# Two transformer blocks on one core: projections by token in pairs of 512 moving columns, the first convolution tap on ScalarE, and the halves of the sigmoids folded away

## The chip, the cores and the metric

The kernel runs on one core of a Trainium2 chip. Its time is the device time of one execution in microseconds, the median of the runs. TensorE does matmuls and transposes, VectorE (DVE), ScalarE (ACT) and GpSimd (POOL) work elementwise, and SyncE (SP) starts the transfers of weights. All inputs and outputs are float32.

## The reference

One sequence of 256 tokens, 1024 wide, goes through two blocks. Only what the change touches stands here.

```python
# block 1
h = rmsnorm(x, norm_mix_g)
rq, rk, rv, rg, dq, dk, dv = split(h @ w_in)                 # 7 x 512 columns
ret_out  = silu(rg) * rmsnorm(retention(rq, rk, rv))
diff_out = rmsnorm(diff_attention(dq, dk, dv), g) * (1 - li)
x = x + concat(ret_out, diff_out) @ w_out
x = x + peer(rmsnorm(x, norm_ffn_g), ...)                    # 16384 experts, 8 heads x 16 chosen
x = rmsnorm(x, final_norm_g)
# block 2
h = rmsnorm(x, norm1)
a_q, a_k, a_v, beta, alpha, a_gate, b_f, b_i, b_q, b_gate, g_a, g_b = split(h @ w_in_2)
qkv = silu(causal_conv(concat(a_q, a_k, a_v), conv_a))       # 4 taps, 3072 channels
o_a = rmsnorm(gated_delta_rule(l2norm(q), l2norm(k), v, sigmoid(beta), ...)) * silu(a_gate)
o_b = rmsnorm(hgrn2(silu(b_q), f, b_i)) * sigmoid(b_gate)
mix = sigmoid(g_a) * (o_a @ w_branch_a) + sigmoid(g_b) * (o_b @ w_branch_b)
x = x + mix @ w_out_2
x = x + peer(rmsnorm(x, norm2), ...)
return rmsnorm(x, final_norm)
```

`peer` projects to queries, takes the top 16 of 128 x 128 keys per head, gathers a row of `u` and one of `v` for each chosen expert, and sums `gate * gelu(u . x) * v`.

## The kernel before

The program is written out engine by engine: `tensor_program`, `scalar_program`, `vector_program`, `gpsimd_program` and `sync_program` each issue their instructions in a fixed order, and wait on semaphores looked up by key (`on(("full", key))` for a PSUM bank that TensorE has filled, `on(("taken", key))` for one that has been read out). No scheduler changes this order. What an engine waits for holds up everything that stands behind it in its own program.

Four stages follow each other: the mixer of block 1 (0 to about 171 us), its experts (to about 832), the mixer of block 2 (to about 1336) and its experts (to the end). The expert stages gather 256 times 128 rows of 8 KB each by indirect DMAs that POOL issues; for each, DVE makes a dot product, ScalarE gelu and a diagonal, and TensorE weighs the row in (L605).

**Projections.** Every weight is split in two fp32r parts. SP loads blocks of 128 x 1024 floats into `ring`, a block is two pieces of 512. ScalarE copies a piece to its high part (L903, `parts<-ring`), and DVE (L1299) or POOL (L2141) subtracts it to get the low part; `by_pool` says which of them. There are `PARTS` = 6 slots for split pieces: the split of piece p waits until TensorE has used piece p - 6. The call `ahead(n)` in each program moves this on by n pieces, to six pieces beyond its position. So ScalarE's last split of `ahead(4)` in an item waits until TensorE has finished that very item. A product is three matmuls (`mm3`, L358 to L360): high x low, low x high, high x high; the features of x have a high part `xh` and a low part `xl` as well.

An item of 256 output columns takes four pieces, each with two of the eight 128-row chunks. `by_feature` holds the weights stationary and streams the 256 tokens; `by_token` holds a block of 128 tokens stationary and streams 256 weight columns, for both blocks of tokens into one PSUM bank. Either is 48 matmuls of 256 columns. By token go `rv`, `rg`, `dv` (two items each), `x1` (`w_out`, four), `ag`, `bi`, `bg`, `ga`, `gb` (four each), `yb` (four) and `x3` (`w_out2`, four): 38 items. `w_out` and `w_out2` are done in two halves, first chunks 0 to 3 for all columns, then 4 to 7, since the last features come late. After each item of the second half the sum is added to `xA` (L1371), and TensorE transposes it back (`turned`, L445), so that item 0 of the expert queries can begin.

**Banks.** `bank(key)` gives the eight PSUM banks in turn, skips those in `kept`, and waits for the last holder to be read out.

**The second mixer in order.** Twelve items of convolution channels (`conv`): DVE makes four taps a channel (`taps`, L1820 and L1823), ScalarE a tanh (`conv_tanh`, L1184), DVE silu from it (`conv_silu`, L1834 and L1836). Then item 0 of `ag`, twelve groups of transposes (L684) whose banks ScalarE (L914) and DVE (L1310) copy in turn, the other `ag` items with the broadcasts of gaps (L692), the unit norm, the delta rule with its inverse, and seven levels of the hgrn recurrence. Between these stand the `fillers`: `bf`, `bq`, `bi`, `ya`, `bg`, `ga`, `gb`. In the levels, DVE computes an exponent (`level_ex`, L1997), ScalarE its exponential (L1235), DVE the operands (`level_qk`, L2006), TensorE the products (L819), DVE takes them (`level_taken`, L2018). ScalarE's program for a level is: split four pieces, empty the item's bank, exponential. After level 6's exponential comes the one of the ends (L1266). Last are `yb`, the sum of both branches, and `x3`.

A sigmoid is computed as 0.5 + 0.5 tanh(z / 2): a tanh on ScalarE, a `tensor_scalar` on DVE, and a `tensor_tensor` with what it gates (`gated` L1483 to L1487, `conv_silu`, `finish`, L2092, L2103, L2104).

## Time and profile before

| | us |
|---|---|
| median of 3 runs | 2007.17 (2005.45 to 2007.4) |
| the profiled execution | 2005.91, its span 2004.1 |
| TensorE matmul busy | 1699.6 (85%) |
| DVE busy | 1329.5 (66%) |
| ScalarE busy | 922.0 (46%) |
| POOL busy | 838.7 (42%) |
| matmuls by token, 256 columns (three rows) | 1824, mean 286 to 291 ns each |
| matmuls by feature, 256 columns (three rows) | 2112, mean 284 to 311 ns each |

A matmul's row holds its whole passage through the array, and successive ones overlap; what it costs in a stream is the distance from one start to the next. In the rows below, "idle before" or the brackets at a row's end say how long the engine stood still before it and which instruction it waited for.

### The profile page before, as it was taken

What the parts mean: (1) busy time and instruction counts of PE and PEld (TensorE: products, weight loads), DVE (VectorE), ACT (ScalarE), POOL (GpSimd) and SP (SyncE); (2) the same over time, 40 slices, a digit from 0 to 9 for tenths busy, and PEclk for the clock granted to TensorE, in tenths of its full rate; (3) what the DMA queues carried; (4) which work ended last, traced back from release to release, by engine and by line L of the source; (5) the groups of instructions that cost most, each with busy time, mean ns of one, the idle gap of its engine ahead of it and who ended that gap; (6) DMA issues with size and microseconds to landing.
All of it is one profiled execution on the core that took longest, in us unless ns stands there. A gap on an engine that the chain in (4) does not pass through costs nothing.

```text
span 2004.1 us, 22628 instructions
## 1 busy us (share of the span) xinstructions
PE 1699.6 (85%) x7622; PEld 1042.9 (52%) x7622; DVE 1329.5 (66%) x2888; ACT 922.0 (46%) x2398; POOL 838.7 (42%) x764
## 2 busy tenths in 40 slices
PE   8987899877778878798899999988998777787777
PEld 7985444422322222498899989974444222232222
DVE  4567766766776664588847764467776767666654
ACT  5554545444544443464425444455444444444443
POOL 4334333333333333387616464553333333333331
PEclk9999999999999999999999999999999999999999
DMA  7447999999999999654303333569999999999996
GB/s 255 128 157 280 421 421 421 421 421 422 421 421 422 421 421 422 241 160 135 95 22 106 106 106 116 179 245 421 421 421 422 421 421 421 422 422 421 421 422 285
DMA packets 102052, 637.60 MB, mean 318 GB/s; under 512 B 11264, under 2 KB 12544, under 8 KB 36144
## 3 DMA queue, kind: packets, MB, share of 16 engines
q0 software_dynamic: 75216, 543.73, 65.4%
q1 hardware_dynamic: 26720, 92.43, 14.2%
q8 instruction: 60, 0.98, 0.2%
q14 instruction: 56, 0.46, 0.1%
HBM read 635.07 MB, written 1.05 MB: 317 GB/s over the span
## 4 chain that ended last, share of the span: by engine, by line
PE 37%; DMA 35%; DVE 15%; ACT 8%; issue 3%; POOL 1%; SPq 0%; DVEq 0%; ACTq 0%; POOLq 0%
DMA arena<-in_uv,arena 32%; PE pb L605 18%; PE pb L358 4%; PE pb L359 4%; PE pb L360 4%; ACT arena L1053 3%; DMA spare<-in_uv,arena 3%; DVE arena L1646 3%; PE pb L431 1%; DVE arena L1823 1%; PE pb L741 1%; DVE arena L1836 1%; PE pb L732 1%; ACT arena L1048 1%; POOL parts L2141 1%
## 5 line engine op out<-in xcount | busy, mean ns | idle before, releaser
L605 PE MATMUL pb<-arena 128*128 128x512 f32 x1848 | 914.3, 625 | 219.3 <-ACT arena L1053 218.2
L1646 DVE SCALAR_TENSOR_TENSOR arena<-arena,pb 128x1024 f32<-128x1024 f32 x462 | 563.4, 1220 | 372.4 <-DMA arena<-in_uv,arena 372.4
L2163 POOL DMA_INDIRECT arena<-in_uv,arena x462 | 438.3, 949 | 723.2 <-PE pb L605 680.6
L605 PEld LDWEIGHTS pb<-arena 128*128 128x128 f32 x1848 | 324.5, 193 | 776.0 <-ACT arena L1053 515.4
L2141 POOL TENSOR_TENSOR parts<-ring,parts 128x512 fp32r<-128x512 f32 x230 | 339.3, 1498 | 325.6 <-ACT parts L903 324.2
L1045 ACT ACTIVATE arena<-arena 128x1 f32<-128x1 f32 x512 | 103.3, 202 | 625.3 <-DVE arena L1646 572.0
L903 ACT ACTIVATE parts<-ring 128x512 fp32r<-128x512 f32 x328 | 197.6, 626 | 213.1 <-PE pb L360 188.7
L1053 ACT ACTIVATE arena<-cst,arena 128x128 f32<-128x128 f32 x512 | 205.5, 401 | 47.4 <-ACT arena L1048 0.4
L358 PE MATMUL pb<-xl,parts 128*128 128x256 f32 x704 | 218.7, 311 | 9.0 <-POOL parts L2141 4.7
L359 PE MATMUL pb<-xh,parts 128*128 128x256 f32 x704 | 200.0, 284 | 0.0
L360 PE MATMUL pb<-xh,parts 128*128 128x256 f32 x704 | 200.0, 284 | 0.0
L358 PE MATMUL pb<-parts,xh 128*128 128x256 f32 x608 | 176.8, 291 | 12.5 <-POOL parts L2141 4.9
L359 PE MATMUL pb<-parts,xl 128*128 128x256 f32 x608 | 174.0, 286 | 0.0
L360 PE MATMUL pb<-parts,xh 128*128 128x256 f32 x608 | 173.8, 286 | 0.0
L1048 ACT ACTIVATE arena<-arena 128x1 f32<-128x1 f32 x512 | 150.8, 294 | 18.8 <-ACT arena L1045 0.4
L358 PEld LDWEIGHTS pb<-xl,parts 128*128 128x128 f32 x704 | 135.9, 193 | 21.3 <-issue 15.0
L359 PEld LDWEIGHTS pb<-xh,parts 128*128 128x128 f32 x704 | 135.8, 193 | 9.7 <-issue 9.7
L360 PEld LDWEIGHTS pb<-xh,parts 128*128 128x128 f32 x704 | 135.6, 193 | 0.0
L1299 DVE TENSOR_TENSOR parts<-ring,parts 128x512 fp32r<-128x512 f32 x98 | 77.5, 804 | 74.7 <-ACT parts L903 74.3
L358 PEld LDWEIGHTS pb<-parts,xh 128*128 128x128 f32 x608 | 118.6, 195 | 13.6 <-POOL parts L2141 5.1
L605 PE MATMUL pb<-spare,arena 128*128 128x512 f32 x200 | 100.7, 627 | 23.3 <-ACT arena L1053 23.2
L359 PEld LDWEIGHTS pb<-parts,xl 128*128 128x128 f32 x608 | 118.6, 195 | 0.3 <-issue 0.2
(297 smaller groups left out, 1771.4 us busy)
## 6 DMA issues: line engine op xcount, KB each, us to landing
ring<-in_w_in SPq DMA_DIRECT2D x108, 512.0 KB, 3.6
ring<-in_wq SPq DMA_DIRECT2D x32, 512.0 KB, 5.1
ring<-in_w_out SPq DMA_DIRECT2D x16, 512.0 KB, 3.7
arena<-in_uv,arena POOLq DMA_INDIRECT x462, 20.2
ring<-in_wa SPq DMA_DIRECT2D x8, 512.0 KB, 3.4
ring<-in_wb SPq DMA_DIRECT2D x8, 512.0 KB, 3.6
arena<-in_sk POOLq DMA_DIRECT2D x2, 1024.0 KB, 7.1
arena<-in_tail POOLq DMA_DIRECT2D x1, 1280.0 KB, 11.2
```

Of the source, the lines that this page charges most:

```text
L358: pe.matmul(o, lh, rl, start=start, stop=False, skip_group_check=True)
L359: pe.matmul(o, ll, rh, start=False, stop=False, skip_group_check=True)
L360: return pe.matmul(o, lh, rh, start=False, stop=stop, skip_group_check=True)
L605: ins = pe.matmul(ys[hf][:, :], diags[:, k % 4, :], lands[k % LANDS][:, D + hf * 512:D + (hf + 1) * 512], start=k % (8 * K) == 0, stop=k % ...
L903: ac.activation(split(p)[0], raw(p), ACT.Copy).then_inc(*up("a_hi", ("hi", p)))
L1045: ac.activation(acted[:, k:k + 1], hidden[:, k:k + 1], ACT.Gelu).then_inc(*up("a_gelu", ("gelu", e, k)))
L1048: ac.activation(weight_of[:, k:k + 1], acted[:, k:k + 1], ACT.Copy, scale=gate[:, k:k + 1]).then_inc(*up("a_weight", ("weight", e, k)))
L1053: ac.activation(diags[:, k % 4, :], ident, ACT.Copy, scale=weight_of[:, k:k + 1]).then_inc(*up("a_diag", ("diag", e, k)))
L1299: ve.tensor_tensor(lo, raw(p), hi.bitcast(F32), ALU.subtract).then_inc(*up("v_lo", ("lo", p)))
L1646: ve.scalar_tensor_tensor(z, z, 1.0, xg[t], ALU.mult, ALU.mult, accum_out=hidden[:, k:k + 1]).then_inc(*up("v_dot", ("dot", e, k)))
L2141: gp.tensor_tensor(lo, raw(p), hi.bitcast(F32), ALU.subtract).then_inc(*up("g_lo", ("lo", p)))
L2163: gp.indirect_dma_start(lands[k % LANDS], None, rows_uv, bass.IndirectOffsetOnAxis(ap=eidx[:, k:k + 1], axis=0)).then_inc(*up(f"dma_rows{k ...
```

## The change

- **Pairs.** Items by token are taken two at a time. A piece now holds one 128-row chunk of 512 columns (`weight` lays the blocks named in `pairs` out so), and `pair_pieces` makes six matmuls of 512 columns of it, one bank for each block of tokens. The first item of a pair takes chunks 0 to 3, the second 4 to 7; the two banks are `kept` between them, and are emptied after the second, each by an operation of 128 x 512. `w_out` and `w_out2` have two pairs in each half, and the blocks' order in the plan follows.
- **Transposes back.** In the second half of `x1` and `x3` the first two banks of `turned` come after the second piece of the second pair, the last two after the first piece of query item 0. ScalarE's squares are two of 512 columns for each half.
- **First tap.** `first_tap` on ScalarE writes tap 0 of a channel; DVE makes the other three.
- **Halves folded.** A gate is `(tanh + 1) * z` in one `scalar_tensor_tensor` on DVE. The factor 2 is taken up by what follows: by the eps and scale of the norms, by `beta_half`, by 0.5 as the gain of the features of `w_out2`.
- **Order.** The features 0 and 1 of `w_out2` are transposed after the third `yb` item, 2 and 3 after the first piece of `x3`'s second pair. In level 4 ScalarE's next splits stand before the exponential of the ends. Of the lows of `conv` and `ag` one piece in eight goes from POOL to DVE.

```diff
-                blocks = [*range(0, 8, 2), *range(1, 8, 2)]
+                blocks = [0, 1, 4, 5, 2, 3, 6, 7]
...
+            if name == "w_in2" and i < 32:
+                return p % 8 != 2
...
+            def pair_pieces(os, key, name, tag, phase):
+                for c in range(4 * phase, 4 * phase + 4):
+                    p, hi, lo = piece(name)
+                    pq.wait_ge(*on(("taken", (tag, c // 2))))
+                    for t in range(NT):
+                        s = slice(t * P, (t + 1) * P)
+                        ins = mm3(os[t], xn[0][:, c, s], xn[1][:, c, s], hi, lo, c == 0, c == NC - 1)
+                        if c == NC - 1 and t == 0:
+                            ins.then_inc(*full((*key, 0)))
+                    ins.then_inc(*used(p, (*key, 1) if c == NC - 1 else None))
+                    if c == 3:
+                        at[("front", key)] = on(("used", p))
+                    yield
...
             def by_token(key, name, tag):
-                o = bank(key)
-                for q in range(4):
-                    p, hi, lo = piece(name)
...
+                what, i = key
+                key = what, i // 2
+                if i % 2 == 0:
+                    pairs[key] = [bank((*key, t)) for t in range(NT)]
+                    kept.update(place[(*key, t)] for t in range(NT))
+                for _ in pair_pieces(pairs[key], key, name, tag, i % 2):
+                    pass
+                if i % 2:
+                    kept.difference_update(place[(*key, t)] for t in range(NT))
...
+                    for n, _ in enumerate(pair_pieces(x1[i], ("x1", i), "w_out", "w_out", half)):
+                        if (half, i, n) == (1, 1, 1):
+                            for c2 in range(2):
+                                turned(("raw", 1), c2, ("taken", ("x1", 0, 0)), ("taken", ("x1", 0, 1)))
...
+                def turned_last():
+                    x = "x1" if e == 1 else "x3"
+                    for c2 in range(2, 4):
+                        turned(raw, c2, ("taken", (x, 1, 0)), ("taken", (x, 1, 1)))
...
+            def residual(x, e):
+                ahead(4)
+                squares(f"ffn{e}", 0, [("taken", (x, 0, t)) for t in range(NT)], 512)
+                features_hi(("raw", e), lambda c: gains[f"ffn{e}"][:, c:c + 1], ("taken", (x, 0, 1)), (0, 1))
+                ahead(4)
...
+            def first_tap(i):
+                key = ("conv", i)
+                aq.wait_ge(*full(key))
+                for cc in range(2):
+                    ch = 2 * i + cc
+                    ac.activation(CT[:, ch, :], half(key)[:, cc, :], ACT.Copy, scale=c_conv[:, 3, ch:ch + 1]).then_inc(
+                        *up("a_taps", ("tap", i, 0, cc)))
...
                 if i:
-                    conv_tanh(i - 1)
+                    first_tap(i - 1)
+                if i > 1:
+                    conv_tanh(i - 2)
                 next(gate_steps, None)
+            first_tap(11)
+            conv_tanh(10)
             conv_tanh(11)
...
                 if lev == 4:
+                    ahead(4)
+                    pos[0] -= 4
                     aq.wait_ge(*on("ends"))
                     ac.activation(EX[1], EX[1], ACT.Exp).then_inc(*up("a_hgrn", "ends_exp"))
...
-            features_hi("w_out2", lambda c: ones[:, 0:1], ("full", ("yb", 3)), (0, 1))
+            features_hi("w_out2", lambda c: 0.5, ("front", ("yb", 1)), (0, 1))
...
                 vq.wait_ge(*on(("rg", "tanh", t)))
-                ve.tensor_scalar(tmp, tmp, 0.5, 0.5, ALU.mult, ALU.add).then_inc(*up("v_gate", ("rg", "half", t)))
-                vq.wait_ge(*on(("rg", "half", t)))
-                ve.tensor_tensor(tmp, tmp, TK[:, t, 512:1024], ALU.mult).then_inc(*up("v_gate", ("rg", "silu", t)))
+                ve.scalar_tensor_tensor(tmp, tmp, 1.0, TK[:, t, 512:1024], ALU.add, ALU.mult).then_inc(
+                    *up("v_gate", ("rg", "silu", t)))
...
                 vq.wait_ge(*on(("conv_tanh", i)))
-                ve.tensor_scalar(tm, tm, 0.5, 0.5, ALU.mult, ALU.add).then_inc(*up("v_silu", ("conv_half", i)))
-                vq.wait_ge(*on(("conv_half", i)))
-                ve.tensor_tensor(y2, tm, y2, ALU.mult).then_inc(*up("v_silu", ("silu", i)))
+                ve.scalar_tensor_tensor(y2, tm, 1.0, y2, ALU.add, ALU.mult).then_inc(*up("v_silu", ("silu", i)))
...
-            ve.tensor_scalar(BGf, BGf, 0.5, 0.5, ALU.mult, ALU.add).then_inc(*up("v_gate", "bg_half"))
-            vq.wait_ge(*on("bg_half"))
...
-            ve.tensor_tensor(OB, OB, BGf, ALU.mult).then_inc(*up("v_gate", "hgrn"))
+            ve.scalar_tensor_tensor(OB, BGf, 1.0, OB, ALU.add, ALU.mult).then_inc(*up("v_gate", "hgrn"))
```

ScalarE at the end of the convolutions, before. L903 are the splits, L1184 the tanh of an item, L1194 a small exponential, L914 with 128x2x256 the copy of an `ag` item, and with 128x512 the six copies of the transposed groups.

```order
L1184 ACTIVATE arena<-arena 128x512
L903 ACTIVATE parts<-ring 128x512 x4
L1184 ACTIVATE arena<-arena 128x512 x2
L1194 ACTIVATE small<-small 128x16
L903 ACTIVATE parts<-ring 128x512 x4
L914 ACTIVATE arena<-pb 128x2x256
L914 ACTIVATE arena<-pb 128x512 x6
```

The same place after: L911 the splits, L1197 the first taps, L1205 the tanh, L1219 the small exponential, L922 the copies.

```order
L911 ACTIVATE parts<-ring 128x512 x4
L1197 ACTIVATE arena<-pb,cols 128x256 x2
L1205 ACTIVATE arena<-arena 128x512
L1197 ACTIVATE arena<-pb,cols 128x256 x2
L1205 ACTIVATE arena<-arena 128x512 x2
L1219 ACTIVATE small<-small 128x16
L911 ACTIVATE parts<-ring 128x512 x4
L922 ACTIVATE arena<-pb 128x512 x6
```

The first taps of an item stand behind the splits of the next one, each tanh stands an item later than it did, and the copy of the first `ag` item no longer stands ahead of the six.

ScalarE in hgrn levels 4 and 5, before: L1235 and L1266 are the exponentials of a level and of the ends, L1136 the tanh that empties the bank of an item.

```order
L1235 ACTIVATE arena<-arena 128x2048
L903 ACTIVATE parts<-ring 128x512 x4
L1136 ACTIVATE arena<-pb 128x2x256
L1235 ACTIVATE arena<-arena 128x2048
L1266 ACTIVATE arena<-arena 128x2048
L903 ACTIVATE parts<-ring 128x512 x4
L1136 ACTIVATE arena<-pb 128x2x256
```

The same levels after, with L1264 and L1297 the exponentials and L1149 the tanh of one bank of a pair.

```order
L1264 ACTIVATE arena<-arena 128x2048
L911 ACTIVATE parts<-ring 128x512 x4
L1264 ACTIVATE arena<-arena 128x2048
L911 ACTIVATE parts<-ring 128x512 x4
L1297 ACTIVATE arena<-arena 128x2048
L1149 ACTIVATE arena<-pb 128x512 x2
L911 ACTIVATE parts<-ring 128x512 x4
```

Four splits moved from behind the exponential of the ends to ahead of it, and an even item has no bank to empty.

ScalarE in `x3`'s second half, before: L938 with `cols` are the high parts of the transposed rows, L929 the squares, L924 the root.

```order
L929 ACTIVATE arena,small<-xA 128x256 x2
L938 ACTIVATE xh<-pb,cols 128x256 x2
L903 ACTIVATE parts<-ring 128x512 x2
L929 ACTIVATE arena,small<-xA 128x256 x2
L938 ACTIVATE xh<-pb,cols 128x256 x4
L924 ACT_TABLE_LOAD
L924 ACTIVATE small<-small 128x2
```

And after: L946 the high parts, L937 the squares, L932 the root.

```order
L937 ACTIVATE arena,small<-xA 128x512 x2
L946 ACTIVATE xh<-pb,cols 128x256 x4
L911 ACTIVATE parts<-ring 128x512 x4
L946 ACTIVATE xh<-pb,cols 128x256 x4
L937 ACTIVATE arena,small<-xA 128x512 x2
L932 ACT_TABLE_LOAD
L932 ACTIVATE small<-small 128x2
```

The high parts come in two groups of four, and the squares of the second half moved behind the last group.

## Rows read from the trace of the kernel before

**Rows 1.** Stretches: length, PE PEld DVE ACT POOL busy, PEclk, DMA share, GB/s.

```profile
0.00:171.00 171.00, 149.27 (x1171) 145.15 (x1172) 100.22 (x202) 92.23 (x210) 64.76 (x55) 0.97 0.53 177
171.00:832.00 661.00, 539.12 (x1343) 219.27 (x1341) 448.74 (x1117) 297.89 (x883) 243.23 (x256) 0.98 1.00 413
832.00:1336.00 504.00, 470.64 (x3781) 460.18 (x3782) 333.49 (x465) 234.38 (x428) 288.41 (x197) 0.98 0.38 122
```

**Rows 2.** Waits of TensorE in the two mixers: us in total, times, longest.

```profile
PE pb L534 <- DVE arena L1487: 5.8, 1, 5.8
...
PE pb L358 <- POOL parts L2141: 9.6, 6, 4.9
...
PE pb L358 <- DVE parts L1299: 3.9, 1, 3.9
PE pb L684 <- ACT arena L914: 2.7, 1, 2.7
PE pb L358 <- DVE xl L1331: 2.7, 2, 2.1
```

**Rows 3.** Timeline of TensorE: start, length, line, tiles, shape, count, idle before.

```profile
93.69 0.28 PE L359 MATMUL pb<-parts,xl 128*128 128x256 f32 x1
...
110.59 0.28 PE L359 MATMUL pb<-parts,xl 128*128 128x256 f32 x1
...
939.78 3.60 PE L692 MATMUL pb<-arena,cst 128*128 128x512 f32 x8
...
1186.57 0.41 PE L358 MATMUL pb<-parts,xh 128*128 128x256 f32 x1 [4.89 <-POOL parts L2141]
...
1189.76 0.41 PE L358 MATMUL pb<-parts,xh 128*128 128x256 f32 x1
```

**Rows 4.** Stretches again, behind the first mixer's long wait.

```profile
117.00:122.00 5.00, 5.00 (x25) 4.76 (x25) 4.51 (x9) 1.68 (x4) 0.00 (x0) 0.52 0.59 210
```

**Rows 5.** Timeline of DVE in the first mixer, the gate of the retention.

```profile
109.87 1.53 DVE L1483 TENSOR_SCALAR arena<-arena 128x512 f32<-128x512 f32 x1
...
113.72 1.48 DVE L1483 TENSOR_SCALAR arena<-arena 128x512 f32<-128x512 f32 x1
...
115.95 0.69 DVE L1487 TENSOR_TENSOR arena<-arena 128x512 f32<-128x512 f32 x1
```

**Rows 6.** Timeline of TensorE, first and last matmul of query item 0.

```profile
149.84 0.36 PE L358 MATMUL pb<-xl,parts 128*128 128x256 f32 x1
...
158.09 0.28 PE L360 MATMUL pb<-xh,parts 128*128 128x256 f32 x1
```

**Rows 7.** Timelines of DVE and ScalarE at the end of the convolutions.

```profile
907.79 0.86 DVE L1820 TENSOR_SCALAR arena<-pb,cols 128x256 f32<-128x256 f32 x2
...
...
911.85 1.66 DVE L1836 TENSOR_TENSOR arena<-arena 128x512 f32<-128x512 f32 x1
913.43 0.86 DVE L1820 TENSOR_SCALAR arena<-pb,cols 128x256 f32<-128x256 f32 x2
...
914.90 0.63 ACT L903 ACTIVATE parts<-ring 128x512 fp32r<-128x512 f32 x1 [0.75 <-PE pb L360]
...
926.43 1.06 ACT L914 ACTIVATE arena<-pb 128x512 f32<-128x512 f32 x2
...
930.49 3.08 DVE L1310 COPY arena<-pb 128x512 f32<-128x512 f32 x5
```

**Rows 8.** Timeline of ScalarE: a copy of 256 columns with a scale.

```profile
90.75 0.46 ACT L977 ACTIVATE arena<-pb,small 128x256 f32<-128x256 f32 x1
```

**Rows 9.** Timeline of ScalarE in the hgrn levels.

```profile
1176.15 1.91 ACT L1235 ACTIVATE arena<-arena 128x2048 f32<-128x2048 f32 x1 [6.68 <-DVE arena L1998]
1182.22 1.91 ACT L1266 ACTIVATE arena<-arena 128x2048 f32<-128x2048 f32 x1 [4.17 <-DVE arena L2061]
1184.04 2.17 ACT L903 ACTIVATE parts<-ring 128x512 fp32r<-128x512 f32 x4
```

**Rows 10.** Timeline of DVE: the halving in the hgrn norm.

```profile
1218.64 2.32 DVE L2092 TENSOR_SCALAR arena<-arena 128x2048 f32<-128x2048 f32 x1
```

303 lines of the change are left out of this document (146 added, 157 removed).

## The prediction

> **What bounds the kernel now.** I read the table of stretches first. The two expert stages (171 to 832 us and 1336 to 2004 us) are DMA-bound (busy share 1.00 in the first; the second reads alike), and the change touches none of their work; they can only start earlier. The two mixers (0 to 171 and 832 to 1336 us) hold TensorE at 87% and 93% with the DMA engines at half or less [rows 1]. So the question is what a mixer's TensorE time is made of. The waits of TensorE are few: one of 5.8 us in the first mixer, and in the second 9.6 us on POOL's lows (4.9 in one piece), 3.9 on a DVE low, 2.7 on ScalarE's copies, 2.7 on `xl` [rows 2]. All else is issue-bound matmul. A third cost hides behind the waits: after such a wait the granted clock falls, to a mean of 0.52 from 117 to 122 us, near 1.2 GHz [rows 4].
>
> **Matmuls: the spacing.** Inside three projections by token a matmul of 256 columns follows the last every 0.120 us: 47 groups of three between 93.69 and 110.59 us [rows 3]. 256 columns at 2.4 GHz are 0.107, so 13 ns are not columns. Four matmuls of 512 columns in plain f32 make 8 records over 3.60 us, less the last one's 0.59: 0.430 each, which is twice 512 columns (0.213) and 2 ns per pass. And after the 4.9 us wait, at 1.2 GHz, 15 matmuls of 256 columns take 3.19 us (1186.57 to 1189.76), 0.213 each, the columns and nothing else. Both say that the 13 ns are a floor set by loading weights (every matmul has its own load), and that a stream 0.213 us long hides it. So I take 0.216 for a 512-column fp32r matmul. A pair of blocks costs 96 x 0.120 = 11.5 us now and 48 x 0.216 = 10.4 after: **1.2 us a pair, 0.6 an item** (11.57 at the 0.1205 that whole items show). Bounds: 0.215 from the plain f32 rows, and 0.240 if the 13 ns grew with the columns (no gain). There are 19 pairs, 22.8 us if all were on the path; below I count only where TensorE is what ends last.
>
> By the Trainium skill (TensorE: Matmul & The Clock Gate, section Back-to-back issue gap) the isolated gap is columns/2.4 + 2.5 ns. The trace agrees at 512 columns and disagrees at 256, where the page's formula gives 109 ns and the rows 120; by the formula a pair would save almost nothing (218 against 216 ns), by the rows 1.2 us. The measurement decides; the case where widening gains nothing is a rival below.
>
> **First mixer.** (a) TensorE's 5.8 us wait is for `mixed`, a DVE chain. DVE works from 109.87 to 116.64 without a gap on six operations, of which the change removes two `tensor_scalar` (1.53 and 1.48) [rows 5]. What is left is four of 0.69 to 1.6; POOL's lows overlap them, so I take 4.6 us for the 6.8: 2.2 saved, and 1.3 more since the ops before it follow two items by token (2 x 0.6). TensorE arrives 1.8 earlier too and waits about 5 us, so the clock falls as now: **-3.5**. (b) First half of `x1`, one pair's worth of columns, TensorE-bound: **-1.2**. (c) Second half of `x1` and item 0 of the queries. Now the last query matmul starts at 158.09; item 0 began at 149.84 and should take 5.8 us, but is cut by two waits and a transposition each [rows 6]. After, the first two transposed banks come within the second pair, the last two after the first query piece: with E the end of `x1`, piece 0 to E+1.5, transposes to 2.4, piece 1 to 3.9, pieces 2 and 3 (their `xl` at 3.8 and 4.6) to 6.7. Half 10.4 + two transpositions 0.9 + 6.7 = 18.0 against 21.4 from 137.0 on: **-3.4**. The squares of the second half now stand behind four copies on ScalarE and end at E+5.3, the scale at E+6.2 to 7.5, beside the key products at E+7.4: covered, with nothing to spare.
>
> **Convolutions to gates.** DVE is full here: its first taps start at 907.79 and 913.43, 5.64 us apart, and conv 11 ends on TensorE at 914.7 (ScalarE's split released at 914.90), where DVE is an item behind [rows 7]. The change takes a tap (0.86) and the halving off each item. But ScalarE's four splits of item i end only when TensorE has finished item i, and the new first tap of item i-1 stands behind them. So DVE now starts taps 10 at 916.3 and is not freed as much as it seems: first taps 10 and 11 to 917.7, DVE taps 11 to 922.2, silu 11 at 923.6, ScalarE's four splits to 925.2, copies then (now 926.43); DVE, after four small operations of 3.7 us that POOL slows, from 928 (now 930.49). Six copies of 0.61 end at 931.8 and TensorE's transposes at 930.9 instead of 934.1: **-3.1**. With two banks kept for the gate rows six rotate instead of eight, which binds here: group n+6 waits for copy n. Bounds: 0 (first taps delay taps 11 by as much as DVE wins) and -6.4 (everything as early as TensorE allows). ScalarE has 4 x 0.54 + 0.63 + 2 x 0.41 (a first tap's nearest row [rows 8]) + 1.27 = 4.9 of 5.8 us, so it is not the bound; `taps` of the next item are not waited for by anybody else than the bank rotation. Moving one low in eight to DVE is hidden in its idle time. In conv itself TensorE never waits now: 0.
>
> The Trainium skill (SBUF — State Buffer, section Who interferes with whom) says that a DVE instruction with two SBUF inputs and a GpSimd one that reads SBUF exclude each other. The trace agrees: a product of two SBUF tiles takes 1.66 us beside POOL's lows and 0.69 without [rows 5, 7]. The new `scalar_tensor_tensor` has the same two inputs, so by the page it stays exposed; the sums here use the slow figure where POOL works.
>
> (d) Gate rows 1 to 3: -1.8, but the first broadcast of gaps takes the kept bank, and ScalarE has a split (0.63) and a copy (0.6) to do first: +1.3. **-0.5**. The unit chain after it moves with it. (e) `bi`: two pairs, but the delta norm on DVE, ended 0.4 us before TensorE needs it, moves only by the first item: **-1.0**.
>
> **Levels.** ScalarE's exponential of level 6 ends at 1178.06, then it waits for DVE and does the last one from 1182.22, and only then the splits (1184.04) for which TensorE stands still from 1181.7 to 1186.57, then 15 matmuls and more at half clock [rows 3, 9]. The change puts the splits at 1178.06. TensorE's two items and levels also get shorter (5.2 + 3.5 us a level), but DVE's chain of a level is 10.0 us long (exponentials end last there) and takes no part. I get: third piece of `ga0` at 1180.3, level 6 to 1186.9, the carried products wait for DVE until 1188.3 and end at 1190.2, now 1196.6: **-6.3**. What is late next is that DVE chain. (f) `ga1` **-0.6**.
>
> **hgrn norm.** The low that TensorE awaits 3.9 us stands behind DVE's norm; L2092, 2.32 us, goes [rows 10]: **-2.5**, with 0.2 from an earlier start. Rest of `gb`: 3.5 items, **-2.1**. **yb and x3**: yb -2.4, the 2.1 wait on `xl` goes since the transposes stand an item earlier -2.1, `x3` first half -1.2, second half and item 0 as in (c) -3.4: **-9.1**.
>
> Sum: 3.5+1.2+3.4+3.1+0.5+1.0+6.3+0.6+2.5+2.1+9.1 = 33.3. Against it stand new hand-overs (pairs copied at their end, six banks): four of the size of the short waits of 0.5 to 0.9 us, +2.5. The profiled execution took 2005.9 us (span 2004.1); 2005.9 - 33.3 + 2.5 = 1975.1. The median shown is 1.3 us above that execution: **1976 us**. Halving and folding change no other time: scales by 4 go into existing instructions, and the weights keep their bytes and DMAs.
>
> **Rivals.** *Widening gains nothing* (the 13 ns scale with columns, to 0.240): the 13 us of matmul terms go, waits stay shorter: 1987. *Only matmuls gain*: the DVE and ScalarE chains end when they do now (POOL contention, first taps late), so terms (b), half of (c), (d) to (f), gb, yb, x3 at 1.2 a pair: 11.4 us, 1995. For it speaks that DVE's chains are 100% busy; against it, that removed operations lie on them. *The clock stays up*: the waits shrink enough that four stretches of some 4 us at half clock go, 2 us each: 1967. *Slower*: fp32r of 512 columns streams at the plain f32 rate, the only 512-column rows there are (0.430): 912 x (0.430 - 0.240) = 173 us more, 2150. It decides from 0.262, where 912 x 0.022 eats the 20 us of waits. Against it: 256 columns take one pass. *No change*: new waits from six banks and ScalarE's first taps eat all 31 us; 2003 to 2011.
>
> **How the numbers follow.** Forecast (1967 to 1986) 0.50; only matmuls 0.17; widening gains nothing 0.12; clock stays up 0.10; no change 0.04; slower 0.07. The range 1963 to 1996 leaves out half the clock case, a little of the matmul case, no change and slower: 0.18. A measurement can tell about 0.2% (4 us) from no change. Faster 0.89, same 0.04, slower 0.07.
>
> **What would show it.** Right: 512-column fp32r matmuls 0.214 to 0.220 apart; `mixed` wait 4 to 5 us; no wait over 2 us in `ga0`; qk transposes end 16 us after conv 11 (now 19.4); item 0 of the queries under 7 us long; expert stages as long as now (661, 668). Wrong: spacing of 0.24 or more; TensorE waits on `bank` releases of several us behind ScalarE; first taps that make the convolution stage slower than 5.77 us an item.

## The result, and the profile after

The changed kernel takes 2001.0 us (median of 12 runs, 1997.1 to 2004.0); the kernel before, on the same chips, 2007.3 us (12 runs, 2005.2 to 2010.7). The ratio is 0.9969 with a 95% interval of 0.9961 to 0.9976: 0.3% faster, 6.3 us. The forecast was 31 us, 1976 us with a range of 1963 to 1996. The sign was right and the time lies outside the range. The profiled execution took 2001.3 us, its span 1999.5.

First the table of stretches of the changed kernel, the stretches of [rows 1] (length, busy time of TensorE, its weight loads, VectorE, ScalarE and GpSimd with instructions, granted clock, DMA share, GB/s):

```profile
0.00:171.00 171.00, 145.23 (x895) 129.51 (x896) 95.66 (x188) 88.19 (x193) 62.56 (x55) 0.96 0.50 174
171.00:832.00 661.00, 542.80 (x1374) 224.54 (x1373) 450.94 (x1126) 298.71 (x884) 242.28 (x256) 0.98 0.99 412
832.00:1336.00 504.00, 470.89 (x3142) 429.35 (x3140) 314.60 (x443) 248.95 (x457) 284.68 (x193) 0.98 0.37 126
```

DVE's work in the second mixer fell by 19 us (333 to 315) and ScalarE's rose by 15, as the change says. TensorE's busy time there did not fall, but the stretch has a fixed length: whatever is saved in it lets later work move in, so this number doesn't say what 14 pairs gave. Then the waits of TensorE, in total, times and the longest, beside [rows 2]:

```profile
PE pb L360 <- DVE parts L1331: 5.6, 3, 3.0
PE pb L360 <- POOL parts L2177: 5.1, 6, 1.7
...
PE pb L360 <- DVE xl L1363: 4.5, 2, 2.9
PE pb L360 <- ACT arena L984: 4.3, 1, 4.3
PE pb L833 <- ACT arena L1149: 3.5, 1, 3.5
...
PE pb L698 <- ACT arena L922: 2.4, 1, 2.4
...
PE pb L669 <- DVE small L1842: 2.0, 1, 2.0
...
PE pb L552 <- DVE arena L1522: 1.3, 1, 1.3
```

The long wait for `mixed` is 1.3 us now, was 5.8; the one on a POOL low in `ga0` is down from 4.9. Two new ones stand in their place that were in no row of before: 4.3 us on ScalarE's copy of the `rg` pair (L984) and 3.5 us on its copy of the `bg` pair (L1149).

Where the 4.6 us between the two spans came from shows best in a table of stretches between marks in TensorE's timeline, since a mark is the same matmul in every kernel. Each number is the start of one matmul less the start of the one before in the list; the last columns are for the experiments below (banks: `e1_banks`; folding: `e6_foldonly`; all: `e12_all`), and "expected" is the forecast's own terms put into the same stretches.

| Stretch on TensorE, up to the first | before | after | change | expected | banks | folding | all |
|---|---|---|---|---|---|---|---|
| matmul by token | 65.6 | 68.8 | +3.2 | 0 | 66.6 | 65.6 | 67.2 |
| transposition of `mixed` | 51.2 | 53.2 | +2.0 | -3.5 | 51.5 | 50.3 | 51.7 |
| product with the keys (x1, item 0) | 42.4 | 41.5 | -0.9 | -4.6 | 39.9 | 42.6 | 40.2 |
| matmul of the second mixer (experts 1) | 677.3 | 677.0 | -0.3 | 0 | 677.0 | 677.3 | 677.0 |
| product of the decays G (L669) | 25.9 | 27.9 | +2.0 | 0 | 27.5 | 26.0 | 24.9 |
| matmul by token behind the convolutions | 52.4 | 53.9 | +1.5 | 0 | 53.9 | 52.4 | 52.4 |
| broadcast D (L706) | 25.1 | 22.5 | -2.6 | -2.4 | 22.4 | 16.8 | 16.2 |
| matmul of `bf` | 15.0 | 14.5 | -0.5 | -1.2 | 14.5 | 15.0 | 14.4 |
| product of the level diagonals | 169.0 | 167.9 | -1.1 | -1.0 | 168.0 | 168.3 | 168.0 |
| product OB (levels, `ga1`) | 80.2 | 81.1 | +0.9 | -6.9 | 78.3 | 81.4 | 78.4 |
| transposition of `summed` | 77.4 | 71.4 | -6.0 | -6.4 | 73.1 | 72.9 | 70.7 |
| product with the keys (x3, item 0) | 43.4 | 39.4 | -4.0 | -7.3 | 40.3 | 43.1 | 39.4 |
| end | 679.4 | 680.4 | +1.1 | 0 | 680.4 | 679.8 | 680.3 |

Three stretches do what was forecast in this profile (D, `bi`, hgrn norm), x3 about half of it, x1 a fifth, and two turned round: `mixed`, and the levels. Three places where nothing was expected lost 6.7 us: the start, the decays, the convolutions.

**The spacing.** Rows of TensorE's timeline of the changed kernel: start, length, shape. The first two rows are of the pair that started behind the 4.3 us wait; the others are the head and the tail of the first half of `x1`.

```profile
108.97 0.63 PE L362 MATMUL pb<-parts,xh 128*128 128x512 f32 x1
...
110.68 0.63 PE L360 MATMUL pb<-parts,xh 128*128 128x512 f32 x1
...
130.01 0.39 PE L360 MATMUL pb<-parts,xh 128*128 128x512 f32 x1
130.24 0.40 PE L361 MATMUL pb<-parts,xl 128*128 128x512 f32 x1
...
139.77 0.39 PE L361 MATMUL pb<-parts,xl 128*128 128x512 f32 x1
140.00 0.39 PE L362 MATMUL pb<-parts,xh 128*128 128x512 f32 x1
```

From 130.01 to 140.00 the timeline has 45 matmuls, so 44 steps of 0.227 us. 512 columns at 2.4 GHz are 0.213; 14 ns are left, as 13 ns were at 256 columns [rows 3]. They do not hide behind a longer stream. At half clock, between 108.97 and 110.68, four steps take 0.4275 each, 512 columns at 1.2 GHz being 0.427: there nothing is left over, as at 256. The forecast took the rows at half clock for a proof that a stream of 0.213 us hides the 13 ns; at full clock a stream of the same length does not. A pair is 48 x 0.013 = 0.6 us shorter, not 1.2, so 19 pairs can give 12 us and not 23.

### The profile page after: what moved, and what is told of

It reads as the page before. It is cut to its first block, busy times and chain, and to the rows that moved or that the text cites. A ratio compares the mean times of both kernels' runs of the same rounds, so it can differ in the third digit from the quotient of the medians.

```text
span 1999.5 us, 20753 instructions
## 1 busy us (share of the span) xinstructions
PE 1694.3 (85%) x6710; PEld 997.9 (50%) x6710; DVE 1303.5 (65%) x2852; ACT 929.2 (46%) x2403; POOL 827.9 (41%) x756
## 4 chain that ended last, share of the span: by engine, by line
PE 41%; DMA 34%; DVE 13%; ACT 8%; issue 3%; POOL 1%; SPq 0%; ACTq 0%; DVEq 0%
DMA arena<-in_uv,arena 30%; PE pb L619 19%; PE pb L360 5%; PE pb L362 5%; PE pb L361 5%; DMA spare<-in_uv,arena 4%; ACT arena L1060 3%; DVE arena L1683 3%; PE pb L448 1%; PE pb L755 1%; PE pb L746 1%; DVE parts L1331 1%; ACT arena L1055 1%; PE pb L833 1%; ACT L1052 1%
## 5 line engine op out<-in xcount | busy, mean ns | idle before, releaser
L2177 POOL TENSOR_TENSOR parts<-ring,parts 128x512 fp32r<-128x512 f32 x222 | 329.0, 1504 | 330.2 <-ACT parts L911 329.0
L911 ACT ACTIVATE parts<-ring 128x512 fp32r<-128x512 f32 x328 | 199.1, 628 | 224.2 <-PE pb L362 200.9
L1331 DVE TENSOR_TENSOR parts<-ring,parts 128x512 fp32r<-128x512 f32 x106 | 88.0, 842 | 95.2 <-ACT parts L911 95.2
L360 PE MATMUL pb<-parts,xh 128*128 128x512 f32 x304 | 122.0, 401 | 9.5 <-ACT arena L984 4.3
L362 PE MATMUL pb<-parts,xh 128*128 128x512 f32 x304 | 119.1, 392 | 0.0
L361 PE MATMUL pb<-parts,xl 128*128 128x512 f32 x304 | 119.0, 391 | 0.0
L1683 DVE SCALAR_TENSOR_TENSOR spare<-spare,pb 128x1024 f32<-128x1024 f32 x50 | 61.0, 1220 | 45.4 <-DMA spare<-in_uv,arena 45.4
L2199 POOL DMA_INDIRECT spare<-in_uv,arena x50 | 47.6, 952 | 79.1 <-PE pb L619 78.5
```

The costliest lines, as they stand in the source:

```text
L360: pe.matmul(o, lh, rl, start=start, stop=False, skip_group_check=True)
L361: pe.matmul(o, ll, rh, start=False, stop=False, skip_group_check=True)
L362: return pe.matmul(o, lh, rh, start=False, stop=stop, skip_group_check=True)
L911: ac.activation(split(p)[0], raw(p), ACT.Copy).then_inc(*up("a_hi", ("hi", p)))
L1331: ve.tensor_tensor(lo, raw(p), hi.bitcast(F32), ALU.subtract).then_inc(*up("v_lo", ("lo", p)))
L1683: ve.scalar_tensor_tensor(z, z, 1.0, xg[t], ALU.mult, ALU.mult, accum_out=hidden[:, k:k + 1]).then_inc(*up("v_dot", ("dot", e, k)))
```

## The experiments

Each was measured in 4 to 11 runs beside the kernel before on the same chip; on the four chips used the kernel before has medians from 2007.3 to 2008.3 us.

**e1: the banks.** The rotation skips two banks at two places, nothing else:

```diff
+                if (name, i) == ("dv", 0):
+                    opened[0] += 2
                 (by_token if name in ("rv", "rg", "dv") else by_feature)((name, i), "w_in", "mix")
...
+                if lev == NLEV - 1:
+                    opened[0] += 2
                 for q in range(2):
                     o = bank(("lev", lev, q))
```

> The changed kernel, but the rotation of PSUM banks skips two at two places: ahead of the dv pair (banks 1 and 2 instead of 7 and 0, which the rg pair has just ended on) and ahead of level 6 (1 and 2 instead of 7 and 0, which hold the second bg pair). Theory A (banks): the two new waits of the changed kernel, 4.3 us on ScalarE's copy of rg and 3.5 us on ScalarE's copy of bg, are waits for banks alone, and the half clock behind them is lost with them: first place 4.3 saved plus some 1.5 of clock less what `mixed` now waits (about 3), second place 3.5 plus 4 of clock less about 1.5 of a wait for the carried products; in all 7 to 9 us, 1992 to 1994. Theory B (chains): DVE's and ScalarE's chains end when they do, so the waits move on to `mixed` and to the carried products and nearly nothing is won: 1999 to 2001.

Measured: 1993.0 us (1990.0 to 1997.8), ratio 0.9926 [0.9912, 0.9939], 8.0 us below the changed kernel. Theory A. Why the waits were there: a pair holds two banks of the eight until its second item ends, the pointer of the rotation walks over the other six meanwhile, and the next one that opens a bank gets those that the pair has just ended on. ScalarE's timeline of the changed kernel at the first place:

```profile
103.65 0.63 ACT L911 ACTIVATE parts<-ring 128x512 fp32r<-128x512 f32 x1 [0.67 <-PE pb L362]
104.30 1.28 ACT L932 ACT_TABLE_LOAD   x1
105.59 0.20 ACT L932 ACTIVATE small<-small 128x4 f32<-128x4 f32 x1
107.12 0.20 ACT L932 ACTIVATE small<-small 128x4 f32<-128x4 f32 x1 [1.33 <-DVE small L1351]
107.24 0.67 ACT L984 ACTIVATE arena<-pb,small 128x512 f32<-128x512 f32 x1
```

TensorE ended the `rg` pair at 103.6. Its copy stands behind two roots, a table load and a wait for DVE, to 107.9; `dv` got the same bank and started at 107.96. With other banks the wait is gone, but TensorE now waits 6.0 us for `mixed` as it did before: the stretch comes back to 51.5, no better than 51.2. The DVE chain there ends no earlier for the folding, in this company. In the next stretch 1.7 us are won: the late `dv` pair had a third wait behind it, 1.9 us ahead of the attention's products (L497), and that one is gone too. In the levels it is 2.8. The start's 2.2 us lie ahead of both repaired places and are scatter. The profiles of all kernels with pairs, the early splits and either rotation say the same with less chance in it. From the first matmul by token to the keys of x1 the three with the collision (the changed kernel, `e3_tapdve`, `e7_tap_early`) take 94.7 us and the six without it 91.3 to 92.1. From the level diagonals to the keys of x3 the means are 193.5 and 189.4, but single profiles of the second kind spread from 185.8 to 192.1. So the repair is worth 3 us in the first mixer and about 4 in the second. Timeline of TensorE with the banks repaired:

```profile
118.11 1.94 PE L554 MATMUL pb<-cst,arena 128*128 128x128 f32 x8 [6.03 <-DVE arena L1526]
...
1181.69 3.68 PE L837 MATMUL pb<-arena 128*128 128x64 f32 x32
...
1187.39 2.90 PE L846 MATMUL pb<-arena 128*128 128x128 f32 x12 [2.02 <-DVE arena L2102]
```

and the same place in the changed kernel, with the granted clock of that time under it:

```profile
1191.28 7.09 PE L833 MATMUL pb<-arena 128*128 128x64 f32 x32 [3.54 <-ACT arena L1149]
```

```profile
1190.00:1200.00 10.00, 8.72 (x41) 8.73 (x42) 3.88 (x5) 3.78 (x7) 5.63 (x4) 0.50 0.38 125
```

The 32 products of level 6 take 7.09 us at half clock and 3.68 at full: in this profile the wait of 3.5 us cost as much again behind itself. (In `e7_tap_early` the same wait was followed by 6.07 us for them, so the amount is not fixed.)

**e2: the early splits.** The four splits that the change put ahead of ScalarE's last exponential are taken out:

```diff
                 if lev == 4:
-                    ahead(4)
-                    pos[0] -= 4
                     aq.wait_ge(*on("ends"))
```

> The changed kernel without the four early splits of ScalarE ahead of its last exponential of the levels (as in the kernel before). Theory B (shared path of DVE and POOL): POOL's four lows, which now run beside DVE's products of level 6 and its ends, are what lengthens that chain by 3.3 us; without them the last exponential starts about 3.3 us earlier (as before, 6.1 us behind the one ahead of it instead of 9.4), and the 4.9 us wait of ga0 on POOL's low comes back: the same time within 2 us, 1999 to 2003. Theory A (banks): the early splits are worth their 4.3 us and the bank alone is the loss; taking them away costs 3 to 4 us more: 2004 to 2005.

Measured: 1999.4 us (1995.9 to 2002.6), ratio 0.9960 [0.9947, 0.9972]: no slower than the changed kernel, whose interval it overlaps. Theory B. The rows of the changed kernel there, DVE, GpSimd and ScalarE:

```profile
1179.48 1.91 ACT L1264 ACTIVATE arena<-arena 128x2048 f32<-128x2048 f32 x1 [7.14 <-DVE arena L2030]
1181.29 2.18 ACT L911 ACTIVATE parts<-ring 128x512 fp32r<-128x512 f32 x4
1181.42 1.23 DVE L2038 TENSOR_TENSOR arena<-arena 128x1024 f32<-128x1024 f32 x1 [1.98 <-ACT arena L1264]
1181.99 7.94 POOL L2177 TENSOR_TENSOR parts<-ring,parts 128x512 fp32r<-128x512 f32 x4 [3.63 <-ACT parts L911]
1182.56 2.32 DVE L2039 TENSOR_TENSOR arena<-arena 128x1024 f32<-128x1024 f32 x1
1184.81 2.30 DVE L2092 TENSOR_TENSOR arena<-spare 128x1024 f32<-128x1024 f32 x1
1187.03 1.76 DVE L2093 COPY arena<-spare 128x1024 f32<-128x1024 f32 x1
...
1188.83 1.91 ACT L1297 ACTIVATE arena<-arena 128x2048 f32<-128x2048 f32 x1 [5.35 <-DVE arena L2093]
1190.64 1.07 ACT L1149 ACTIVATE arena<-pb 128x512 f32<-128x512 f32 x2
```

Without the early splits, ScalarE in `e2_noearly`:

```profile
1175.36 1.91 ACT L1264 ACTIVATE arena<-arena 128x2048 f32<-128x2048 f32 x1 [4.95 <-DVE arena L2028]
...
1181.67 1.91 ACT L1295 ACTIVATE arena<-arena 128x2048 f32<-128x2048 f32 x1 [4.41 <-DVE arena L2091]
```

The splits did move up, and TensorE's 4.9 us for a low became 0.6 (4.1 again in e2). But GpSimd's four lows now lie on DVE's chain: of two products of one shape the one ahead of them takes 1.23 us and the one beside them 2.32, and the last exponential starts 9.35 us behind the one before it, where it was 6.07 [rows 9] and is 6.31 in e2. Behind that exponential stands the copy of `bg`, and level 6 waits for its bank. By the Trainium skill (SBUF — State Buffer, section Who interferes with whom) DVE with two SBUF inputs and a reading GpSimd exclude each other; the trace agrees, 1.23 against 2.3. The forecast named that rule for the convolutions and did not apply it here, where its own step moved the lows.

**e3 and e7: the first tap.** `e3_tapdve` puts the first tap back on DVE (the two `activation` of `first_tap` out, `tensor_scalar` for s = 0 in `taps` as before). `e7_tap_early` leaves it on ScalarE and moves it:

```diff
             for i in range(12):
-                ahead(4)
+                ahead(1)
                 if i:
                     first_tap(i - 1)
+                ahead(3)
```

> The changed kernel with the first tap of each convolution back on DVE, all else as changed. Prediction's step: first taps on ScalarE are worth about 2 of the 3.1 us up to the transposes of q and k, so 2003. Rival: the first tap behind four splits delays DVE's taps by an item and so the chain of the delta gates (wait 1.98 instead of 0.85 us, then half clock for 3.4 us, 2.6 us in all); with the tap on DVE these come back: 1999 to 2001, with the convolutions' 432 matmuls 52.1 us long instead of 53.6.

> The changed kernel, but ScalarE does the first tap of the convolution before behind one split of the next item instead of four. Theory: the 4.4 us that the first tap on ScalarE costs are its place, four splits late, which puts DVE's taps ahead of the delta gates' chain and ahead of the copies of q and k: most of it comes back, 1997 to 1998.5. Rival: it is the 0.8 us an item of work on ScalarE, wherever it stands: 2000 to 2001.

Measured: 1996.6 us (1993.0 to 1998.1), ratio 0.9942 [0.9929, 0.9955], with the tap on DVE, and 1995.4 (1993.2 to 1996.1), ratio 0.9932 [0.9919, 0.9946], with the early one. Both about 5 us better than the changed kernel, somewhat more than the theory gave: its place is the cost, not its work. By stretches it is 1.6 us at the decays, 1.5 in the convolutions, and up to D 0.9 with the tap on DVE and 3.4 with the early one, of which about 1.6 is a granted clock that stayed up (see e9). The forecast counted it a gain. DVE's timeline in the changed kernel, where the decays are made:

```profile
861.68 2.43 DVE L1858 SCALAR_TENSOR_TENSOR arena<-pb,cols,arena 128x255 f32<-128x255 f32 x6 [4.29 <-ACT arena L1197]
864.03 0.17 DVE L1825 TENSOR_SCALAR small<-small 128x16 f32<-128x16 f32 x1
...
868.17 0.17 DVE L1842 SCALAR_TENSOR_TENSOR small<-small 128x16 f32<-128x16 f32 x1 [1.42 <-ACT small L1171]
```

and with the tap on DVE:

```profile
858.76 0.17 DVE L1822 TENSOR_SCALAR small<-small 128x16 f32<-128x16 f32 x1 [1.93 <-ACT small L1165]
...
862.92 0.18 DVE L1839 SCALAR_TENSOR_TENSOR small<-small 128x16 f32<-128x16 f32 x1 [1.42 <-ACT small L1171]
863.01 0.87 DVE L1856 TENSOR_SCALAR arena<-pb,cols 128x256 f32<-128x256 f32 x2
```

A first tap behind four splits, each of which waits for TensorE, comes an item late. So DVE's taps, 2.4 us, fall in front of the small chain for which TensorE waits. The wait grew from 0.9 to 2.0 us, and the granted clock was at half behind it, at the head of the convolutions. With the tap on DVE or early it is 0.4 us, and the convolutions are 52.4 us long again, not 53.9.

**e4 and e6: the change without the folding, and the folding alone.** `e4_pairs` is the changed kernel with all halvings and the first tap back on DVE; `e6_foldonly` is the kernel before with the halvings folded, for instance

```diff
-                ve.tensor_scalar(tm, tm, 0.5, 0.5, ALU.mult, ALU.add).then_inc(*up("v_silu", ("conv_half", i)))
-                vq.wait_ge(*on(("conv_half", i)))
-                ve.tensor_tensor(y2, tm, y2, ALU.mult).then_inc(*up("v_silu", ("silu", i)))
+                ve.scalar_tensor_tensor(y2, tm, 1.0, y2, ALU.add, ALU.mult).then_inc(*up("v_silu", ("silu", i)))
```

> The pairs alone: the changed kernel with every halving an operation of its own again and the first tap on DVE. 0.120 us of spacing at 256 columns and 0.2275 at 512 make a pair 0.65 us shorter, 12 us over 19 pairs where TensorE is the bound in all of them. Theory A (banks): the two bank waits cost some 8 us of it, so about 2003. Theory B: DVE's chains, now longer by the halvings again, take the rest too: 2006 or more, no faster than before. If the folding had been worth what the prediction gave it (some 6 us), this is at least 6 us above the changed kernel, 2007.

> The kernel before with nothing but the halvings folded (blocks of 256 columns, first tap on DVE, all orders as before; beta's half is taken behind the gate chain). The pairs alone were 5.5 us slower than before and the folding on top of them won 16.6 us. Theory C (independent): folding takes DVE work off the path wherever DVE is late, so it wins the same 15 to 17 us here, 1991 to 1993, and the pairs are a loss of some 5 us in both surroundings. Theory D (it repairs): a good part of the 16.6 us is DVE time that the pairs version lacks because it takes one more low in eight from POOL and copies banks whole; from the rows of before I then expect the prediction's own folding terms, 2.2 in the gate, 3 at the convolutions and 2.5 in the hgrn norm, 8 us: 1999 to 2001.

Measured: the changed kernel without folding 2013.2 us (2008.8 to 2014.8), ratio 1.0021 [1.0012, 1.0030], slower than before; folding alone 1993.1 us (1992.4 to 1997.3), ratio 0.9934 [0.9918, 0.9949], 15.2 us below the 2008.3 of its own chip by the medians, and 13 by the ratio. Theory B for the first, theory C for the second: the folding was worth nearly twice the 8 us that I gave it, on either kernel, and the rest of the change cost 5.5 us. `e4_pairs` still holds the moved lows, the early splits and the new orders, so the 5.5 us are not those of the pairs alone. Of the folding's 12.8 us between the two spans, 8.3 lie between the convolutions and D and 4.5 in the hgrn norm. Of the 8.3, 5.6 are waits among the transpositions, and the rest was half clock behind them (0.53 from 927 to 934 us in the kernel before, no half clock there with the folding). TensorE's transpositions of q and k with the folding alone:

```profile
919.89 5.40 PE L684 MATMUL pb<-cst,arena 128*128 128x128 f32 x48
...
930.89 3.60 PE L692 MATMUL pb<-arena,cst 128*128 128x512 f32 x8
```

and in the changed kernel:

```profile
932.91 0.66 PE L698 MATMUL pb<-cst,arena 128*128 128x128 f32 x4 [2.39 <-ACT arena L922]
934.19 3.90 PE L698 MATMUL pb<-cst,arena 128*128 128x128 f32 x20 [0.63 <-DVE arena L1342]
...
944.79 3.70 PE L706 MATMUL pb<-arena,cst 128*128 128x512 f32 x8 [1.21 <-ACT arena L922]
```

With the folding alone all 48 go through in one run, with eight banks to rotate in. The rest of the change laid on top brings waits back, and a further one of 1.2 us at D.

**e5 and e8: both repairs, and then without early splits.**

> Both repairs together: banks skipped at the two places and the first tap back on DVE. If the two losses are apart in the program (banks 8.0 us, first tap 4.4 us in the runs so far), they add: 1988.6, within 1987 to 1990. If the bank waits only hid what the first tap costs, or the other way round, less: 1991 to 1993.

> Both repairs, and without the four early splits. If the early splits only swap a wait for POOL's low against a longer chain on DVE, as in the run without them, the time is that of both repairs less 0 to 2 us, 1987 to 1989. If with free banks the chain on DVE is no longer what ends last there, the early splits win their 4 us and leaving them out costs 2 to 4 us, 1991 to 1993.

Measured: 1991.8 us (1988.9 to 1992.6), ratio 0.9918 [0.9905, 0.9932], and 1992.6 (1992.1 to 1993.8), ratio 0.9924 [0.9911, 0.9938]. The repairs did not add in full: 8.0 and 4.4 us singly, 9 together; whether the missing 3 us are the scatter of the runs or something real, these runs don't tell. The early splits are a draw here too. What they swap is visible (TensorE waits 6.1 us for a low without them), and it comes out even.

**e9 to e12: the stretch up to D.** `e9_pool_low` is e5 without `if name == "w_in2" and i < 32: return p % 8 != 2`, so GpSimd has its low back; `e10` is the banks with the early tap; `e11_rows_first` is e5 with the order changed:

```diff
             by_token(("ag", 0), "w_in2", "n1")
+            by_token(("ag", 1), "w_in2", "n1")
             for g in range(6):
...
             for i in range(1, 4):
-                by_token(("ag", i), "w_in2", "n1")
+                if i > 1:
+                    by_token(("ag", i), "w_in2", "n1")
```

with ScalarE's and DVE's splits, lows and copies moved to match. `e12_all` holds the banks, the early tap, the low and the order.

> Both repairs, and POOL again takes the one low in eight that the change gave to DVE (the first 32 blocks of the second mixer's projections: convolutions and gate rows). From the end of the convolutions to the broadcasts of the decays takes 21.6 us with both repairs and 16.8 with the folding alone. Theory P: DVE's extra low (0.7 us an item, in front of its taps) is what makes the last convolution's result 1.6 us late: that stretch 19 to 20 us, the kernel 1.5 to 2.5 us faster, 1989.5 to 1990. Rival: it is the two banks kept for the gate rows (six rotate), whatever DVE does: stretch 21 to 21.6, 1991 to 1992.

> Banks repaired, first tap on ScalarE behind one split instead of four. With 256-column blocks' banks aside, the first tap early took the same stretch from 21.6 us (tap on DVE) to 19.1. If the two are independent, 2.4 us below both repairs with the tap on DVE: 1989 to 1990. If not: 1991 to 1992.

> Both repairs (first tap on DVE), and the order in the second mixer changed: both items of the first pair of gate rows come ahead of the transposes of q and k, not one, so that no bank is kept through them and they start 5.5 us later, when DVE's last convolution is done. Theory K (kept banks): all waits of the transposes go and the stretch from the end of the convolutions to the broadcasts becomes the sum of its matmuls, 10.9 + 5.4 = 16.4 us against 21.6; the chain of unit norms starts no later. 4 to 5 us less: 1987 to 1988. Rival: the unit norms behind the copies start later by as much and TensorE waits there instead: 1990 to 1992.

> Banks repaired, first tap on ScalarE behind one split, POOL takes the low back, gate rows first. If each of the three acts on the same stretch, it cannot become shorter than its matmuls (16.4 us), so this is as fast as the version with the gate rows first alone, within 1.5 us: 1986 to 1988. If they act in different places, 1984 to 1986.

Measured:

| Kernel | median us (range) | ratio to before, 95% interval | convolutions' end to D |
|---|---|---|---|
| e5, base of these | 1991.8 (1988.9 to 1992.6) | 0.9918 [0.9905, 0.9932] | 21.6 |
| e9_pool_low | 1987.9 (1985.0 to 1990.1) | 0.9902 [0.9886, 0.9918] | 19.9 |
| e10_banks_tapearly | 1988.5 (1985.7 to 1992.4) | 0.9900 [0.9884, 0.9915] | 19.2 |
| e11_rows_first | 1984.5 (1983.4 to 1991.3) | 0.9893 [0.9876, 0.9910] | 17.0 |
| e12_all | 1982.2 (1981.2 to 1984.1) | 0.9874 [0.9859, 0.9889] | 16.2 |

The intervals of e9, e10 and e11 overlap that of e5, so of them only the stretches speak; e12's does not. In e9 the stretch up to D fell by 1.6 us as expected, but theory P is not borne out: the last convolution's result comes 7.6 us after the convolutions' end in both, and the waits among the transpositions are the same, 1.29 and 0.63 us, and 1.21 at D. What differs is the granted clock behind them, 0.57 from 928 to 932 us in e5 and 1.00 in e9. The last 20 transpositions in e5, and in `e8_all_noearly`, which has the code of e5 up to D and so DVE's low as well:

```profile
928.09 4.07 PE L700 MATMUL pb<-cst,arena 128*128 128x128 f32 x20 [0.63 <-DVE arena L1343]
```

```profile
924.36 2.40 PE L700 MATMUL pb<-cst,arena 128*128 128x128 f32 x20 [0.63 <-DVE arena L1341]
```

With the clock up e8 has the 19.9 us of e9. So the 1.6 us are scatter of the clock, and the low is worth nothing there. It is worth 1.5 us at the head of the mixer, where TensorE waited 1.1 us for it: up to the decays' product G (L669) e5 takes 26.3 us, e9 24.8 and e12 24.9. Of e10's gain over e5 up to D, too, only 0.8 us are shorter waits. In e11 every wait of the transpositions is gone, theory K, and in e12 too. TensorE in e12:

```profile
924.19 5.40 PE L699 MATMUL pb<-cst,arena 128*128 128x128 f32 x48
```

e12 is 25 us (1.26%) below the kernel before and 19 below the changed one, and beats both clear of noise. Beside the folding alone, 1993, it shows what everything else is worth once it is placed well: about 11 us. The spacing allows 12 for the pairs, but no run has the pairs and the folding by themselves, and x3 with its new order is 3.7 us shorter as well, so how the 11 divide is not shown.

## Why the prediction was wrong, step by step

Four steps failed above all: the spacing of the wide matmuls, the price of the hand-overs between banks, the first tap on ScalarE, and GpSimd's lows moved beside DVE's chain. One term was too small, the folding. With the waits repaired and the gate rows reordered, `e12_all`, 25 of the forecast's 31 us are there.

**The term that opened the sum.** "I take 0.216" failed: 0.227. The 13 ns belong to each matmul at full clock, at 512 columns as at 256. The rival "widening gains nothing" named 0.240, the spacing at which nothing is won; the measured step lies between the two. This took 0.6 us from every pair, 11 us if all 19 were on the path. By the Trainium skill (TensorE: Matmul & The Clock Gate, section Back-to-back issue gap) the steps would be 109 and 216 ns; the trace has 120 and 227, 11 ns more at either width.

**The hand-overs.** "New hand-overs ... four of the size of the short waits, +2.5" failed. `e1_banks` prices two of them, with what stood behind them, at 8.0 us by the medians and about 7 by the stretches. The step missed is that I looked at who is copied late, and not at which bank comes next; the rotation could have been written out beforehand, and it shows the collision without any time.

**(a) the gate, -3.5, measured +2.0.** The bank wait stood in front (4.3 us). With it gone the wait for `mixed` is 6.0 us and the stretch as before: the folding alone won 0.9 here. The forecast took the two `tensor_scalar` of 1.5 us off and left the others as they were. But the operation that takes their place is slower than the product it replaces, 0.69 us (L1485 of the kernel before). DVE in `e6_foldonly`:

```profile
109.84 1.79 DVE L1483 SCALAR_TENSOR_TENSOR arena<-arena 128x512 f32<-128x512 f32 x1
...
113.30 1.74 DVE L1483 SCALAR_TENSOR_TENSOR arena<-arena 128x512 f32<-128x512 f32 x1
```

Both ran in part beside GpSimd's lows (109.8 to 111.1 and 111.6 to 114.5). The four operations left take 5.9 us, where the forecast had 4.6.

**(b), (c) -4.6, measured -0.9,** -2.5 with the banks repaired. The `xl` wait of 1.6 us ahead of the second half stayed, as the forecast had it, and each of its pairs is 0.6 us longer than forecast. The wait of 1.9 us behind the late `dv` pair was in no term.

**Convolutions to gates, -3.1 with bounds 0 to -6.4.** Measured -2.6 up to D against an expected -2.4, by luck: two errors that cancel. The folding alone won 8.3 us, beyond the bound called "as early as TensorE allows": with the halving gone DVE catches up well before the last item, and the bound itself was too small. The 48 transpositions of the kernel before began at 920.46 and ended at 934.1 us; without waits and at full clock they take 5.4, which leaves 8.2 and not 6.4. The rest of the change gave back 5.7, in waits of 2.4, 0.6 and 1.2 us and half clock behind them. So the sign "qk transposes end 16 us after conv 11" came out (15.8) for another reason than the forecast's. "Moving one low in eight to DVE is hidden in its idle time" failed, by 1.5 us at the head of the mixer (e9). And "In conv itself TensorE never waits now: 0" was true of the convolutions but not of the small chain beside them.

**(d) and (e)** were right within 0.7 us.

**Levels, -6.3, measured +0.9 with `ga1`.** The chain "what is late next is that DVE chain" was named and then priced as it stood before. My own step put GpSimd's lows beside it, and it became 3.3 us longer; without the early splits, in e2, 3.0 of the 3.3 are gone.

**hgrn norm, rest of gb, yb: -6.4, measured -6.0,** in part by luck. TensorE still waits 3.0 us there for a DVE low. Behind that wait the granted clock was 1.00 from 1228 to 1238 us in the changed kernel's profile. In `e3_tapdve` and `e7_tap_early`, with the same instructions in this stretch and the same wait, it was 0.51 and 0.52 for 7 us, and the stretch is 2.7 us longer. **x3 and item 0: -7.3, measured -4.0.** The `xl` wait of 2.1 us did go; the rest is the spacing and item 0, which took 7.8 us and not under 7.

**The first tap** was no term of its own, and was counted within -3.1. `e3_tapdve` makes it a loss of 4.4 us. What pulled the other way is the folding: 13 to 15 us measured where about 8 were given. This error offsets part of the others, so the total is nearer to the forecast than its steps are.

Of the rivals, "no change" (2003 to 2011) got 0.04 and "only matmuls gain" (1995) 0.17. The result lies between the two. The mechanism of "no change", new waits from six banks and from ScalarE's first taps, is what the runs found, beside the smaller gain of a wide matmul. Two of the forecast's own signs of being wrong came: waits of several us on banks behind ScalarE, and longer convolutions.

What stays open: the first 66 us, in which the change alters nothing that I can name, took 68.8 us in the changed kernel's profile (see below), the few microseconds by which the repairs do not add, and how the 11 us beside the folding divide. The stretches of the levels and the hgrn norm are single profiles whose half clock differs from one to the next, so differences there of 3 us between two kernels say little.

## What to carry to other kernels

When a tile is made twice as wide and holds two buffers of a rotation for twice as long, write the rotation out and look at who gets the buffer that has just been finished, and what that buffer's copy stands behind; skipping two banks was worth 7 to 8 us here, where the spacing of all 19 pairs allows 12. An operation that is moved to an idle engine must be placed by its queue, not by its load: behind splits that wait for TensorE it comes an item late. Measure the parts of a combined change apart: here one part won 13 to 15 us, the others lost more than half of it, and the sum looked like a small success.

## What the runs showed of the hardware

An fp32r matmul with a new weight load costs its columns and 13 to 14 ns at full clock, at 256 columns (0.120 us) and at 512 (0.227), and its columns alone at half clock (0.213 and 0.427). With a stationary of 16 columns in place of 128 (`wabs`, 24 matmuls of 256 columns from 846.66 to 849.27 in the kernel before) the step is 0.1135, so the part that is not columns is 7 ns there: it is smaller with narrower weights.

Behind the 3.5 us wait in the levels the granted clock was at half from 1190 to 1200, and behind the 5.8 us wait of before it was 0.52 from 117 to 122 [rows 4] and 1.00 from 122 on. TensorE was busy without a break behind either wait. The longer wait did not have the longer stretch behind it, and the same wait does not have the same one in every run: behind the 3.5 us wait it was 10 us in `e3_tapdve` (0.50 from 1182.5 to 1192.5) and 7 in `e7_tap_early` (0.51 from 1185 to 1192, then 1.00), and behind the 3.0 us wait in the hgrn norm none in the changed kernel and 7 us in those two. So a stretch behind a wait of this size can differ by 2 to 3 us between profiles of the same instructions.

The start scatters in two ways, whichever kernel runs. DVE's two lows at about 13 us, beside three of GpSimd, took 4.4 us together in the changed kernel's profile and 2.6 in `e3_tapdve`. DVE, then TensorE, in the changed kernel:

```profile
13.26 4.40 DVE L1331 TENSOR_TENSOR parts<-ring,parts 128x512 fp32r<-128x512 f32 x2 [0.59 <-ACT parts L911]
18.59 0.36 PE L360 MATMUL pb<-xl,parts 128*128 128x256 f32 x1 [2.94 <-DVE xl L1363]
```

and in `e3_tapdve`:

```profile
12.41 1.12 DVE L1328 TENSOR_TENSOR parts<-ring,parts 128x512 fp32r<-128x512 f32 x1 [0.59 <-ACT parts L911]
13.68 1.53 DVE L1328 TENSOR_TENSOR parts<-ring,parts 128x512 fp32r<-128x512 f32 x1 [0.16 <-ACT parts L911]
16.15 0.36 PE L360 MATMUL pb<-xl,parts 128*128 128x256 f32 x1 [1.35 <-DVE xl L1360]
```

A wait 1.6 us longer, and half clock behind it, make 3 us or more at the first matmul by token: 64.9 to 69.4 us over the profiles of the kernels with pairs. The two without pairs had 65.6 both; whether pairs make the slow start likelier two profiles can't say.
